# Hybrid decoder layer on eight cores: z products around the last logits, the softplus split about the softmax, projections in order D0 A0 D1 A1, third norm in four steps

## The chip, the cores and the metric

One Trainium2 chip, all 8 cores; each core computes its own 64 of the 512 tokens and nothing is exchanged between them. Each core has TensorE (matmuls; the profile shows its weight loads apart as PEld), VectorE (DVE), ScalarE (ACT), GpSimd (POOL) and SyncE (SP), which here only issues transfers. The metric is the device time in microseconds of the slowest core. PSUM has 8 banks of 512 float32 columns, the tile `ps` in the code.

## The reference

Float32 throughout, sequence 512, width 1024, one layer:

```python
n1 = modulate(rmsnorm(h, g_ffn1[l]), sh1, sc1)
h = h + 0.5 * gt1[:, None, :] * swiglu(n1, w1_ffn1[l], w3_ffn1[l], w2_ffn1[l])
n = modulate(rmsnorm(h, g_mix[l]), sh2, sc2)
proj = n @ w_in[l]
q_sb, k_sb, v_sb, q_d, k_d, v_d, q_i, k_i, w_i = jnp.split(proj, SPLIT_POINTS, axis=-1)
y_sb = stick_breaking_attention(heads(q_sb, 8), heads(k_sb, 8), heads(v_sb, 8))
y_d = dsa_attention(q_d, k_d, v_d, heads(q_i, 8), k_i, w_i)
y_sb = y_sb.reshape(B, S, W_SB) @ w_proj_sb[l]
y_d = y_d.reshape(B, S, W_DSA) @ w_proj_dsa[l]
gates = jax.nn.sigmoid(n @ w_gate[l] + b_gate[l])
g_sb, g_d = jnp.split(gates, 2, axis=-1)
mixed = (g_sb * y_sb + g_d * y_d) @ w_out[l]
h = h + gt2[:, None, :] * mixed
n3 = modulate(rmsnorm(h, g_ffn2[l]), sh3, sc3)
h = h + 0.5 * gt3[:, None, :] * swiglu(n3, w1_ffn2[l], w3_ffn2[l], w2_ffn2[l])
```

The stick-breaking mixer (A) takes z = q.k / 8 for strictly earlier keys and weights value s by exp(log_sigmoid(z_s) + sum over later keys j of log_sigmoid(-z_j)). Softplus(z) = -log_sigmoid(-z). The sparse mixer (D) norms q_d and k_d and has a softmax over the top 128 keys of an indexer, with a slope by distance.

## The kernel before

A core turns the sequence so that its own 64 tokens are the last. The first FFN and the keys and values are computed for all 512 tokens, the queries, gates, projections and the second FFN for the 64 own tokens only. One program per engine is written out by hand, with semaphores between them; on each engine the order in the code is the order of the work.

**Weights.** From the mixers on, weights come as 60 units v = 0 to 59 of 1 MB (128 partitions x 2048 float32): X, V0, query units QI, QS, QD, keys K (2), values V1, gates G (8), projections PS (2, mixer A) and PD (2, mixer D), output O (4), second FFN up U (22) and down D (11). They go into 19 slots. SyncE issues them in order of v (`load`, L337); load v waits with `spent(u)` until TensorE has used the unit u that was in its slot (semaphore `w_used`), and for a slot that overlays other data also for a join: z products, turned weights, suffix sums, outputs. `USED` (L63) must list the units in the order in which TensorE uses them; `SLOT_OF` and `FREED_BY` follow from it. Units 30 to 33 (U+3 to U+6) wait for V1 to be used and 34 to 37 for V1 and a join; all later ones stand behind these in SyncE's order. A weight unit is used in halves (`own_half`, L1271) of 2 x 2 products that write 64 partitions each, the two side by side; a float32 product is two records in the profile.

**The mixers' middle.** VectorE picks the top 128 keys in 16 rounds of max and replace (L933, L935), makes `far` (L979, L981) and adds it to the logits that TensorE made (`add_far`, L988), takes the minimum (`least`, L993), ScalarE takes Exp with the sum (L655), VectorE normalises (L1004, L1006), TensorE turns the weights (`turn_weights`, L1373), VectorE copies them to pT (L1013). The logits of heads pairs t = 0, 1, 2 exist early; bank 0 is used twice, so `logits(3)` waits for the first `add_far` (lg_done 1). After it TensorE runs `z_blocks` (L1359) into banks 1, 2, 5, 6, for key blocks 3, 2 and then 1, 0, with the causal mask added by one bf16 product (L1362); `z_done` counts the two calls. Softplus of z for two blocks is Abs, Exp, Ln(1 + x) on ScalarE (L661, L664, L666) and max(z, 0) + that on VectorE (L970); it is then split into a rounded part and a rest (L669, L976), whose suffix sums TensorE adds into z (L1402, L1404), and ScalarE takes Exp (L676). `values(1, 0)` and `values(1, 1)` (L1219 to L1221) make the second half of the A values from V1; bank 4, which the first writes, has to be read before by `add_bias(1)` (L959, gate_done 2).

**Projections and residual.** `group(V_PD, ...)` and so on multiply the two mixers' outputs: D0, D1, then A0, A1 (columns 0 to 255 and 256 to 511 of each token half). VectorE multiplies each with its gate and adds (L1020, L1024, L1026, semaphore mg), `turn_merged` turns each half, ScalarE copies it (L692), and two `group`s with O follow. Their results go over `stage` (ScalarE, L610) and `turn_out` (TensorE) to VectorE, which scales them (L1038), adds them to `h_own` (L1041) and multiplies by the norm's coefficient (L1043); ScalarE squares (L699), VectorE sums (L1045), TensorE sums over partitions (L1453), ScalarE takes the root (L701), VectorE the reciprocal (L1047), the product with it (L1051) and the shift (L1055, `n2_step`). The second FFN's first group waits for n2_step 6 and 7. `gate_turned` (L1439) and `h_turned` (L1449) are turns whose results are needed only at the end. The 11 pairs of U and the 22 halves of D close the kernel.

Of the kernel before, what the change touches and what calls it, by code (L numbers as in the profile page):

```python
# [19 lines left out]
ACT = mybir.ActivationFunctionType  # L20
# [4 lines left out]
P = 128  # L25
# [37 lines left out]
USED = [*range(V_K), *range(V_G, V_G + 4), V_K, *range(V_G + 4, V_PS), V_K + 1, V_V1, V_PD, V_PD + 1, V_PS, V_PS + 1,  # L63
# [38 lines left out]
def layer_kernel(nc, columns, xT, ada_head, ada_rest, first_up, up1, down1, xw, gate_bias, stream, out):  # L102
    ctx = ExitStack()
    with ctx:
# [369 lines left out]
        def _(act):  # L474
# [178 lines left out]
            for t in range(NT):  # L653
                act.wait_ge(lg_min, t + 1)
                a.activation(logit[:, t, :], logit[:, t, :], ACT.Exp, bias=negmax[:, t:t + 1], scale=-1.0,  # L655
                             accum_out=psum_p[:, t:t + 1]).then_inc(p_exp, 1)

            for c in range(2):
# [7 lines left out]
                a.activation(sp[:, two, :], sp[:, two, :], ACT.Ln, bias=1.0).then_inc(sp_step, 1)  # L666
            for c, two in enumerate((slice(2, 4), slice(0, 2))):
                act.wait_ge(sp_done, 2 * c + 2)
                a.activation(sp_hi[c][:], sp[:, two, :], ACT.Copy).then_inc(sp_hi_done, 1)  # L669
# [25 lines left out]
            for c in range(2):  # L695
                m = slice(4 * c, 4 * c + 4)
                to_stage(c, V_O + 2 * c + 2, 4 + 3 * c, 0)
# [17 lines left out]
        def _(dve):  # L715
# [285 lines left out]
            least(NT - 1)  # L1001
            for t in range(NT):
# [4 lines left out]
            softplus(0)  # L1007
# [13 lines left out]
            for c in range(2):  # L1021
                d = slice(c * 256, (c + 1) * 256)
                dve.wait_ge(*spent(V_PS + c))
                v.tensor_tensor(mixed[:, d], gates[0][:, d], ps[:, 5 + c, 0:256], ALU.mult).then_inc(gated, 1)  # L1024
                dve.wait_ge(gated, 3 + c)
# [23 lines left out]
            for c in range(2):  # L1049
                m = slice(4 * c, 4 * c + 4)  # L1050
                v.tensor_tensor(own_x[:, m, :], own_x[:, m, :], std[:].unsqueeze(1).to_broadcast([P, 4, OWN]),  # L1051
                                ALU.mult).then_inc(n2_step, 1)
            for c in range(2):
                dve.wait_ge(n2_step, 4 + c)
                v.tensor_tensor(four(own_n, c), four(own_x, c), coefs(mod[:, 48:56], c), ALU.add).then_inc(n2_step, 1)  # L1055
# [19 lines left out]
        def _(pe):  # L1075
# [280 lines left out]
            def z_blocks(blocks):  # L1356
                for b in blocks:
                    for t in range(NT):
                        ins = pe.matmul(ps[:, Z_BANKS[b], t * P:(t + 1) * P], ksbT[:, t, b * P:(b + 1) * P], qsb[:, t, :],  # L1359
# [23 lines left out]
            keys(3)  # L1383
            pe.wait_ge(lg_done, 1)
            logits(NT - 1)
            pe.wait_ge(consts, 13)
            pe.wait_ge(k_done, NT)
            z_blocks((3, 2))
# [184 lines left out]
```

## Time and profile before

| | |
|---|---|
| median of 3 runs | 591.18 us (590.93 to 625.45) |
| the profiled execution, its own time | 591.6 us |
| its span, slowest core (3) | 590.1 us |
| spans of the other cores | 587.7 to 589.5 us |
| busy share of the span, core 3 | PE 95%, PEld 76%, DVE 52%, ACT 29%, POOL 13% |
| read from HBM per core | 137.7 MB, mean 234 GB/s |

All stretches and start times below are microseconds from the start of the core's span. PE is a TensorE matmul and its length is modelled, so it overlaps the next; starts are measured. The busy share is a mean over stages with different limits: the first 380 us are the first FFN, which the change does not touch; the change lies between 464 and 522 us. In a timeline row, what stands in brackets is the idle time of the engine before the row and what ended it; xN merges N instructions in a row. In a row of stretches each engine has its busy us and (xN) instructions; the last three figures are the granted TensorE clock as a share of 2.4 GHz, the busy share of the DMA engines and GB/s. Line numbers are those of the kernel before.

### The profile page before, as it was taken

To read this page: it belongs to the slowest core of one execution; us is meant where nothing else is said; L and a number is where in the kernel's file an instruction comes from. 1 tells how busy PE (TensorE), PEld (TensorE's weight loads), DVE (VectorE), ACT (ScalarE), POOL (GpSimd) and SP (SyncE) were. 2 spreads that over 40 slices of the span, in tenths; PEclk is the share of its full clock that TensorE was granted. 3 is DMA by queue.
4 is the path that set the end of the run, shared out by engine and by line. 5 is a ranking of instruction groups with operands and counts; after the bars stand their busy time and mean duration, and the time that the engine had idled before them with its cause. 6 is when DMAs were issued, how large, how long until landed. Compare 5 with 4: busy or idle time off the path is not lost.

```text
span 590.1 us, 8451 instructions; the slowest of 8 cores (587.7 to 590.1 us)
## 1 busy us (share of the span) xinstructions
PE 562.9 (95%) x3107; PEld 448.0 (76%) x3107; DVE 307.8 (52%) x484; ACT 172.0 (29%) x233; POOL 74.9 (13%) x103
## 2 busy tenths in 40 slices
PE   2799999999999999999999999999999899979996
PEld 2688888888888888888888889998667796656641
DVE  3899666776767767724113112696377860231111
ACT  5322633223223223222121123455411264220100
POOL 2000111121121121000000002487400000000000
PEclk8599999999999999999999999999999899989999
DMA  8996677887897798533545643023998949999994
GB/s 211 339 344 249 181 239 230 279 254 256 274 280 254 251 297 245 179 136 127 199 161 212 211 158 131 2 72 108 299 329 264 322 142 294 340 337 348 335 348 156
DMA packets 24520, 138.52 MB, mean 235 GB/s; under 512 B 2848, under 2 KB 3104, under 8 KB 12192
## 3 DMA queue, kind: packets, MB, share of 16 engines
q1 hardware_dynamic: 16416, 108.62, 56.0%
q0 software_dynamic: 8064, 29.36, 16.0%
q8 instruction: 25, 0.41, 0.3%
q14 instruction: 15, 0.12, 0.1%
HBM read 137.71 MB, written 0.26 MB: 234 GB/s over the span
## 4 chain that ended last, share of the span: by engine, by line
PE 85%; DMA 6%; DVE 5%; issue 2%; ACT 1%; POOL 0%; DVEq 0%; POOLq 0%; ACTq 0%; SPq 0%
PE ps L1077 19%; PE ps L1078 19%; PE ps L1079 19%; PE ps L1268 10%; DMA ring<-stream 6%; PE ps L1131 2%; PE ps L1135 2%; PE ps L1139 2%; PE ps L1219 1%; PE ps L1220 1%; PE ps L1221 1%; DVE best L933 1%; DVE score L935 1%; PE ps L1359 1%; DVE ssq L772 1%
## 5 line engine op out<-in xcount | busy, mean ns | idle before, releaser
L763 DVE TENSOR_TENSOR w_lo<-raw,w_hi 128x2048 fp32r<-128x2048 f32 x29 | 66.5, 2293 | 116.5 <-ACT w_hi L514 116.5
L1077 PE MATMUL ps<-n_hi,w_hi 128*128 128x512 f32 x312 | 121.6, 390 | 0.0
L1078 PE MATMUL ps<-n_lo,w_hi 128*128 128x512 f32 x312 | 121.4, 389 | 0.0
L1079 PE MATMUL ps<-n_hi,w_lo 128*128 128x512 f32 x296 | 115.1, 389 | 0.0
L514 ACT ACTIVATE w_hi<-raw 128x2048 fp32r<-128x2048 f32 x29 | 55.5, 1912 | 79.9 <-PE ps L1079 79.7
L1077 PE MATMUL ps<-mid,w_hi 128*128 128x512 f32 (+1 forms) x208 | 74.3, 357 | 0.0
L1079 PE MATMUL ps<-mid,w_lo 128*128 128x512 f32 (+1 forms) x208 | 74.1, 356 | 0.0
L1078 PE MATMUL ps<-mid,w_hi 128*128 128x512 f32 (+1 forms) x208 | 74.1, 356 | 0.0
L1077 PEld LDWEIGHTS ps<-n_hi,w_hi 128*128 128x128 f32 x312 | 58.6, 188 | 12.6 <-issue 0.4
L1078 PEld LDWEIGHTS ps<-n_lo,w_hi 128*128 128x128 f32 x312 | 58.6, 188 | 12.1
L720 DVE SCALAR_TENSOR_TENSOR ada_ring<-ada_ring,sc 128x1024 f32<-128x1024 f32 x56 | 66.1, 1220 | 2.1 <-DMA ada_ring<-ada_rest 2.1
L1079 PEld LDWEIGHTS ps<-n_hi,w_lo 128*128 128x128 f32 x296 | 55.6, 188 | 11.4
L430 POOL DMA_DIRECT2D ada_ring<-ada_rest x56 | 29.8, 532 | 202.8 <-DVE ada_ring L720 145.8
L1268 PE MATMUL ps<-ring,own_n 128*64 128x256 f32 x352 | 41.9, 393 | 2.4 <-DVE own_n L1055 2.4
L1077 PEld LDWEIGHTS ps<-mid,w_hi 128*128 128x128 f32 x208 | 39.3, 189 | 5.7
L1079 PEld LDWEIGHTS ps<-mid,w_lo 128*128 128x128 f32 x208 | 39.3, 189 | 5.7
L1078 PEld LDWEIGHTS ps<-mid,w_hi 128*128 128x128 f32 x208 | 39.3, 189 | 5.6
L528 ACT ACTIVATE mid<-nt 128x512 fp32r<-128x512 f32 x22 | 13.9, 635 | 82.3 <-DVE nt L805 82.3
L1268 PEld LDWEIGHTS ps<-ring,own_n 128*64 128x64 f32 x352 | 26.2, 141 | 14.3 <-issue 2.5
L523 ACT ACTIVATE nt<-ps 128x512 f32<-128x512 f32 x22 | 12.8, 588 | 59.7 <-PE ps L1079 59.6
L805 DVE TENSOR_TENSOR nt<-nt,ps 128x512 f32<-128x512 f32 x22 | 14.9, 686 | 23.8 <-PE ps L1079 23.3
L1220 PE MATMUL ps<-ring_lo,n_hi 128*128 128x256 f32 (+1 forms) x96 | 26.9, 280 | 0.0
(245 smaller groups left out, 720.8 us busy)
## 6 DMA issues: line engine op xcount, KB each, us to landing
ring<-stream SPq DMA_DIRECT2D x59, 1024.0 KB, 13.6
ada_ring<-ada_rest POOLq DMA_DIRECT2D x56, 512.0 KB, 7.7
raw<-up SPq DMA_DIRECT2D x18, 1024.0 KB, 7.2
raw<-down SPq DMA_DIRECT2D x11, 1024.0 KB, 6.1
slab<-ada_head SPq DMA_DIRECT2D x8, 1024.0 KB, 23.9
first_raw<-first_up SPq DMA_DIRECT2D x8, 512.0 KB, 22.7
h<-xT SPq DMA_DIRECT2D x4, 512.0 KB, 7.5
ring<-xw SPq DMA_DIRECT2D x1, 800.0 KB, 5.4
```

Source lines behind the costliest of these rows:

```text
L430: pool.dma_start(ada_ring[t % 4][:], ada_rest[t]).then_inc(ada_in[t % 4], 16)
L514: a.activation(w_hi[u % 2][:], raw[u % 2][:], ACT.Copy).then_inc(hi_done, 1)
L523: a.activation(nt[:, t, :], ps[:, 4 * (i % 2) + t, :], ACT.Silu).then_inc(silu_done, 1)
L528: a.activation(mid[:, 2 * i + t, 0, :], nt[:, t, :], ACT.Copy).then_inc(mid_hi_done, 1)
L720: v.scalar_tensor_tensor(out=w, in0=w, scalar=1.0, in1=sc[:], op0=ALU.mult, op1=ALU.mult, accum_out=sum_at).then_inc(done, 1)
L763: v.tensor_tensor(w_lo[u % 2][:], raw[u % 2][:], w_hi[u % 2][:].bitcast(F32), ALU.subtract).then_inc(lo_done, 1)
L805: v.tensor_tensor(nt[:, t, :], nt[:, t, :], ps[:, 4 * (i % 2) + 2 + t, :], ALU.mult).then_inc(mul_done, 1)
L1077: pe.matmul(dst, whi, xhi, start=first, stop=False, skip_group_check=True)
L1078: pe.matmul(dst, whi, xlo, start=False, stop=False, skip_group_check=True)
L1079: return pe.matmul(dst, wlo, xhi, start=False, stop=last, skip_group_check=True)
L1220: pe.matmul(dst, n_hi[:, k, tok], w[1], start=False, stop=False, skip_group_check=True)
L1268: ins = pe.matmul(dst[c * OWN:(c + 1) * OWN], x, w[c], start=first, stop=last, skip_group_check=True)
```

## The change

1. TensorE: `z_blocks((3, 2))` goes ahead of the wait for lg_done 1 and of `logits(3)`; `z_blocks((1, 0))` stays behind it. The first block of each call waits for the copied keys head pair by head pair.
2. ScalarE: the softplus passes of the first two blocks go ahead of the four softmax Exp, those of the other two stay behind them. VectorE: `softplus(0)` goes ahead of the normalisation.
3. The projections run in order D0, A0, D1, A1, with `turn_merged(0)` between D1 and A1 and `turn_merged(1)` after the first half-unit of O instead of after the second; `USED` is changed to match, which exchanges the slots 2 and 8 of four units. VectorE gates and adds per half.
4. ScalarE copies both staged halves before it squares either; TensorE does `turn_out(1)` directly after O and moves `gate_turned` behind it and `h_turned` behind the norm's sums.
5. The third norm's product and shift run in four steps of two blocks (128 columns) each, product and shift in turn, and the second FFN's first group waits for them one by one.

```diff
--- before.py
+++ after.py
@@ -60,7 +60,7 @@
 RING = 9
 
 
-USED = [*range(V_K), *range(V_G, V_G + 4), V_K, *range(V_G + 4, V_PS), V_K + 1, V_V1, V_PD, V_PD + 1, V_PS, V_PS + 1,
+USED = [*range(V_K), *range(V_G, V_G + 4), V_K, *range(V_G + 4, V_PS), V_K + 1, V_V1, V_PD, V_PS, V_PD + 1, V_PS + 1,
         *range(V_O, V_END)]
 JOINED = {V_K + 1: [(11, "used"), (14, "z")],
           V_V1: [(12, "used"), (13, "used"), (18, "used"), (10, "p"), (16, "suffix"), (17, "yd"), (15, "ysb")]}
@@ -650,12 +650,8 @@
             keys(2)
             keys(3)
 
-            for t in range(NT):
-                act.wait_ge(lg_min, t + 1)
-                a.activation(logit[:, t, :], logit[:, t, :], ACT.Exp, bias=negmax[:, t:t + 1], scale=-1.0,
-                             accum_out=psum_p[:, t:t + 1]).then_inc(p_exp, 1)
-
-            for c in range(2):
+            def softplus_steps(c):
+
                 act.wait_ge(z_done, c + 1)
                 for b in (2 - 2 * c, 3 - 2 * c):
                     a.activation(sp[:, b, :], ps[:, Z_BANKS[b], :], ACT.Abs).then_inc(sp_step, 1)
@@ -664,6 +660,13 @@
                 a.activation(sp[:, two, :], sp[:, two, :], ACT.Exp, scale=-1.0).then_inc(sp_step, 1)
                 act.wait_ge(sp_step, 4 * c + 3)
                 a.activation(sp[:, two, :], sp[:, two, :], ACT.Ln, bias=1.0).then_inc(sp_step, 1)
+
+            softplus_steps(0)
+            for t in range(NT):
+                act.wait_ge(lg_min, t + 1)
+                a.activation(logit[:, t, :], logit[:, t, :], ACT.Exp, bias=negmax[:, t:t + 1], scale=-1.0,
+                             accum_out=psum_p[:, t:t + 1]).then_inc(p_exp, 1)
+            softplus_steps(1)
             for c, two in enumerate((slice(2, 4), slice(0, 2))):
                 act.wait_ge(sp_done, 2 * c + 2)
                 a.activation(sp_hi[c][:], sp[:, two, :], ACT.Copy).then_inc(sp_hi_done, 1)
@@ -693,8 +696,9 @@
                              ps[:, 3 * c, 0:256].rearrange("p (k q) -> p k q", q=OWN), ACT.Copy).then_inc(mg_done, 1)
             a.preload_act_table(ACT.Sqrt)
             for c in range(2):
+                to_stage(c, V_O + 2 * c + 2, 4 + 3 * c, 0)
+            for c in range(2):
                 m = slice(4 * c, 4 * c + 4)
-                to_stage(c, V_O + 2 * c + 2, 4 + 3 * c, 0)
                 act.wait_ge(h2, c + 1)
                 a.activation(own_sq[:, m, :], h_own[:, m, :], ACT.Square).then_inc(sq2, 1)
             act.wait_ge(sum2, 1)
@@ -999,12 +1003,12 @@
             add_bias(1)
             add_far(NT - 1)
             least(NT - 1)
+            softplus(0)
             for t in range(NT):
                 dve.wait_ge(p_exp, t + 1)
                 v.reciprocal(pinv[:, t:t + 1], psum_p[:, t:t + 1]).then_inc(p_norm, 1)
                 dve.wait_ge(p_norm, 2 * t + 1)
                 v.tensor_scalar(logit[:, t, :], logit[:, t, :], pinv[:, t:t + 1], None, ALU.mult).then_inc(p_norm, 1)
-            softplus(0)
             softplus(1)
             softplus_lo(0)
             softplus_lo(1)
@@ -1018,11 +1022,9 @@
                 d = slice(c * 256, (c + 1) * 256)
                 dve.wait_ge(*spent(V_PD + c))
                 v.tensor_tensor(gated_d[:, d], gates[1][:, d], ps[:, (1, 7)[c], 0:256], ALU.mult).then_inc(gated, 1)
-            for c in range(2):
-                d = slice(c * 256, (c + 1) * 256)
                 dve.wait_ge(*spent(V_PS + c))
                 v.tensor_tensor(mixed[:, d], gates[0][:, d], ps[:, 5 + c, 0:256], ALU.mult).then_inc(gated, 1)
-                dve.wait_ge(gated, 3 + c)
+                dve.wait_ge(gated, 2 * c + 2)
                 v.tensor_tensor(mixed[:, d], mixed[:, d], gated_d[:, d], ALU.add).then_inc(mg, 1)
 
             def coefs(eight, c):
@@ -1046,13 +1048,13 @@
             dve.wait_ge(std2, 1)
             v.reciprocal(std[:], std[:]).then_inc(n2_step, 1)
             dve.wait_ge(n2_step, 3)
-            for c in range(2):
-                m = slice(4 * c, 4 * c + 4)
-                v.tensor_tensor(own_x[:, m, :], own_x[:, m, :], std[:].unsqueeze(1).to_broadcast([P, 4, OWN]),
+            for b in range(4):
+                m = slice(2 * b, 2 * b + 2)
+                v.tensor_tensor(own_x[:, m, :], own_x[:, m, :], std[:].unsqueeze(1).to_broadcast([P, 2, OWN]),
                                 ALU.mult).then_inc(n2_step, 1)
-            for c in range(2):
-                dve.wait_ge(n2_step, 4 + c)
-                v.tensor_tensor(four(own_n, c), four(own_x, c), coefs(mod[:, 48:56], c), ALU.add).then_inc(n2_step, 1)
+                shift = mod[:, 48:56].rearrange("p (c b) -> p b c", c=2)[:, b, :].unsqueeze(2).to_broadcast([P, 2, OWN])
+                dve.wait_ge(n2_step, 4 + 2 * b)
+                v.tensor_tensor(own_n[:, m, :], own_x[:, m, :], shift, ALU.add).then_inc(n2_step, 1)
 
             for j in range(UP_PAIRS):
                 dve.wait_ge(u_silu, j + 1)
@@ -1356,6 +1358,8 @@
             def z_blocks(blocks):
                 for b in blocks:
                     for t in range(NT):
+                        if b == blocks[0]:
+                            pe.wait_ge(k_done, t + 1)
                         ins = pe.matmul(ps[:, Z_BANKS[b], t * P:(t + 1) * P], ksbT[:, t, b * P:(b + 1) * P], qsb[:, t, :],
                                         start=t == 0, stop=False, skip_group_check=True)
                     if b == NB - 1:
@@ -1381,11 +1385,10 @@
             group(V_G + 4, 4, 4, 0, n_own)
             group(V_G + 6, 4, 4, 256, n_own)
             keys(3)
+            pe.wait_ge(consts, 13)
+            z_blocks((3, 2))
             pe.wait_ge(lg_done, 1)
             logits(NT - 1)
-            pe.wait_ge(consts, 13)
-            pe.wait_ge(k_done, NT)
-            z_blocks((3, 2))
             z_blocks((1, 0))
             pe.wait_ge(gate_done, 2)
             values(1, 0)
@@ -1418,10 +1421,9 @@
             ins.then_inc(ysb_mm, 1)
             pe.wait_ge(yd_done, 2)
             group(V_PD, 2, 1, 0, yd_own)
-            group(V_PD + 1, 2, 7, 0, yd_own)
             pe.wait_ge(ysb_done, 2)
             group(V_PS, 2, 5, 0, ysb_own)
-            group(V_PS + 1, 2, 6, 0, ysb_own)
+            group(V_PD + 1, 2, 7, 0, yd_own)
 
             def turn_merged(c):
                 pe.wait_ge(mg, c + 1)
@@ -1432,26 +1434,25 @@
                 turn(stage[:, c, :], 5 + c, 0, o_turned)
 
             turn_merged(0)
-            group(V_O, 4, 4, 0, mg_own, lambda k: (mg_done, k // 4 + 1), {2: lambda: turn_merged(1)})
+            group(V_PS + 1, 2, 6, 0, ysb_own)
+            group(V_O, 4, 4, 0, mg_own, lambda k: (mg_done, k // 4 + 1), {1: lambda: turn_merged(1)})
             group(V_O + 2, 4, 7, 0, mg_own, None, {3: lambda: turn_out(0)})
+            turn_out(1)
             for m in range(KD):
                 b, c = m // 2, m % 2
                 ins = pe.matmul(ps[c * OWN:(c + 1) * OWN, 4, b * P:(b + 1) * P],
                                 half_gate[:, 1, 4 * c + b:4 * c + b + 1].to_broadcast([P, OWN]), ident[:], start=b == 0,
                                 stop=b == 3, skip_group_check=True)
             ins.then_inc(gate_turned, 1)
-            turn_out(1)
             for c in range(2):
-                if c:
-                    pe.wait_ge(h2, 2)
-                    for m in range(KD):
-                        b, n = m // 2, m % 2
-                        ins = pe.matmul(ps[n * OWN:(n + 1) * OWN, 3, b * P:(b + 1) * P], h_own[:, m, :],
-                                        ident[:], start=b == 0, stop=b == 3, skip_group_check=True)
-                    ins.then_inc(h_turned, 1)
                 pe.wait_ge(sq2_sum, c + 1)
                 ins = pe.matmul(ps[:, 0, 0:OWN], share[:], sq_sum[:, c, :], start=c == 0, stop=c == 1, skip_group_check=True)
             ins.then_inc(sum2, 1)
+            for m in range(KD):
+                b, n = m // 2, m % 2
+                ins = pe.matmul(ps[n * OWN:(n + 1) * OWN, 3, b * P:(b + 1) * P], h_own[:, m, :],
+                                ident[:], start=b == 0, stop=b == 3, skip_group_check=True)
+            ins.then_inc(h_turned, 1)
 
 
             def turn_middle(j):
@@ -1466,7 +1467,7 @@
             for j in range(UP_PAIRS):
                 if j >= 2:
                     pe.wait_ge(u_mul, j - 1)
-                group(V_U + 2 * j, 4, j % 2, 0, own_n, (lambda k: (n2_step, 6 + k // 4)) if j == 0 else None)
+                group(V_U + 2 * j, 4, j % 2, 0, own_n, (lambda k: (n2_step, 5 + 2 * (k // 2))) if j == 0 else None)
                 if j:
                     turn_middle(j - 1)
```

## Rows read from the trace of the kernel before

**Rows 1.** The cores: span in us and mean granted TensorE clock.

```profile
core 0: 588.0 us, clock 0.994
...
core 3: 590.1 us, clock 0.980
```

**Rows 2.** TensorE near the end, timeline, core 3: start, duration, instruction, idle before.

```profile
581.60 1.94 PE L1268 MATMUL ps<-ring,mid_own 128*64 128x512 f32 x8 [0.30 <-DMA ring<-stream]
584.09 1.94 PE L1268 MATMUL ps<-ring,mid_own 128*64 128x512 f32 x8 [0.55 <-DMA ring<-stream]
```

**Rows 3.** The same stretch on core 0, timeline of TensorE.

```profile
566.56 17.39 PE L1268 MATMUL ps<-ring,mid_own 128*64 128x512 f32 x80
```

**Rows 4.** Stretches, core 3: busy by engine; clock, DMA share, GB/s.

```profile
467.72:471.13 3.41, 3.41 (x18) 3.26 (x17) 3.31 (x6) 2.23 (x6) 0.00 (x0) 0.50 1.00 329
478.80:486.70 7.90, 7.90 (x65) 7.73 (x64) 6.03 (x8) 3.24 (x5) 0.00 (x0) 1.00 0.00 1
486.70:583.50 96.80, 91.81 (x683) 54.15 (x681) 16.22 (x42) 16.65 (x33) 0.00 (x0) 0.98 0.97 326
```

**Rows 5.** Load issued when V1 is spent, timeline of SyncE's queue, core 3.

```profile
485.05 0.33 SPq L351 DMA_DIRECT2D ring<-stream  x1
```

**Rows 6.** TensorE from last logits to end of V1, timeline, core 3.

```profile
466.48 0.47 PE L1352 MATMUL ps<-kd_hi,qd 128*128 128x512 f32 x1 [2.22 <-DVE logit L988]
...
467.02 1.27 PE L1359 MATMUL ps<-qsb,ksbT 128*128 128x128 f32 x8
...
472.36 0.36 PE L1219 MATMUL ps<-w_hi,n_hi 128*128 128x256 f32 x1
...
478.19 1.04 PE L1373 MATMUL ps<-ident,logit 128*128 128x128 f32 x8
...
484.81 1.04 PE L1373 MATMUL ps<-ident,logit 128*128 128x128 f32 x8
```

**Rows 7.** TensorE on core 6, timeline: z products, V1, second FFN.

```profile
467.41 1.05 PE L1359 MATMUL ps<-qsb,ksbT 128*128 128x128 f32 x8
...
471.11 0.36 PE L1219 MATMUL ps<-w_hi,n_hi 128*128 128x256 f32 x1
...
520.72 9.91 PE L1268 MATMUL ps<-ring,own_n 128*64 128x256 f32 x64 [2.41 <-DVE own_n L1055]
```

**Rows 8.** VectorE around the last logits, timeline, core 3.

```profile
469.35 0.68 DVE L959 TENSOR_TENSOR gates<-ps,gates 128x512 f32<-128x512 f32 x1
...
470.79 0.69 DVE L993 TENSOR_REDUCE negmax<-logit 128x1 f32<-128x512 f32 x1
...
471.65 0.48 DVE L1006 TENSOR_SCALAR logit<-logit,pinv 128x512 f32<-128x512 f32 x1
...
475.78 1.29 DVE L970 SCALAR_TENSOR_TENSOR sp<-ps,sp 128x512 f32<-128x512 f32 x2 [1.64 <-ACT sp L666]
```

**Rows 9.** ScalarE around the softmax and the softplus, timeline, core 3.

```profile
464.36 0.60 ACT L642 ACTIVATE ksbT<-ps 128x512 f32<-128x512 f32 x1 [13.48 <-PE ps L1079]
...
469.78 0.71 ACT L655 ACTIVATE logit<-logit,negmax 128x512 f32<-128x512 f32 x1
...
472.30 1.07 ACT L661 ACTIVATE sp<-ps 128x512 f32<-128x512 f32 x2
...
474.61 1.06 ACT L666 ACTIVATE sp<-sp 128x1024 f32<-128x1024 f32 x1
```

**Rows 10.** TensorE at the output projection and after the third norm, timeline, core 3.

```profile
508.85 4.54 PE L1268 MATMUL ps<-ring,mg_own 128*64 128x256 f32 x40 [0.63 <-ACT mg_own L692]
...
521.39 8.81 PE L1268 MATMUL ps<-ring,own_n 128*64 128x256 f32 x64 [2.42 <-DVE own_n L1055]
```

**Rows 11.** VectorE at the gates and at the third norm, timeline, core 3.

```profile
505.55 0.43 DVE L1026 TENSOR_TENSOR mixed<-mixed,gated_d 128x256 f32<-128x256 f32 x1
...
516.26 0.42 DVE L1038 TENSOR_TENSOR own_t<-ps,mod 128x256 f32<-128x256 f32 x1 [0.24 <-PE ps L1292]
...
520.15 0.76 DVE L1051 TENSOR_TENSOR own_x<-own_x,std 128x256 f32<-128x256 f32 x2
```

## The prediction, made before the changed kernel ran

> **What bounds the kernel now.** I read the spans of the cores first: core 3 sets the time with 590.1 us, core 0 is 2.1 us shorter [rows 1]. The profiled execution took 591.6 us, so 1.5 us lie around the span; the median of the three runs, 591.18, is 0.4 us lower. Sums are made on core 3's span, and 1.5 - 0.4 = 1.1 us are added to compare with the median.
>
> Next the end of the timeline of TensorE. On core 3 its last two groups of eight matmuls wait 0.30 and 0.55 us for a weight load [rows 2]; on core 0 the same work runs as one block of 80 without a wait [rows 3]. The chain of waits puts a 34 us transfer in front of the last group, but that is the queue ahead of it. So at the end two paths are nearly level: the products of the second FFN in order, and the stream of weights, which is 0.85 us behind on the slowest core.
>
> Then the stretches. From 478.8 to 486.7 the DMA engines move nothing (1 GB/s), from 486.7 to 583.5 they are busy 97% at 326 GB/s [rows 4]. What is late at the end was decided in that hole. The hole ends because the load in slot 0 is issued at 485.05 [rows 5], when the last product with V1 is done: 30 of the 60 units of 1 MB come behind it in SyncE's order. The 1.65 us from 485.05 to 486.7 is its start. After it, enough slots are free that it never runs dry again. **So a microsecond by which V1 is spent earlier is a microsecond off the weight path, and what is saved behind V1 on TensorE alone is worth at most the 0.85 us by which that path is ahead, and then only if the stream follows.**
>
> **Step 1, z products around the last logits.** TensorE finishes the last keys at 464.26 and then idles 2.22 us until the first masked logits exist [rows 6]. It then does the last logits, 0.54 us (466.48 to 467.02), z products from 467.02 to 472.36, and starts V1's values [rows 6]. Part of that was slow: the granted clock is 0.50 of 2.4 GHz from 467.72 to 471.13, after that idle time [rows 4]. Core 6 did the same products without a fall in 467.41 to 471.11, 3.70 us [rows 7]. Half of them and the mask product now go ahead of the logits: 16 of 32 records at about 3.70 / 33 plus a mask of 0.22, say 2.0, leaving 1.7 us. The fourth head's product waits for the copy of the last keys, 464.36 + 0.60 = 464.96 [rows 9], so they end at about 466.4, the logits at 466.95, and the other z products at 468.7.
>
> V1's values also wait for the second gate's bias, though, which VectorE ends at 469.35 + 0.68 = 470.03 [rows 8]; with 0.13 us to pass it on they start at 470.16 instead of 472.36. **That is 2.2 us, not the 3.7 us that the z products give; the other 1.5 us become a pause of TensorE that ends on VectorE.** VectorE's part ahead of this is not touched. Bounds: where the clock had not fallen, as on core 6, z took 1.6 us less before, so 0.6 us are gained; the top is 2.2, since VectorE is not faster. I take 2.2, the slowest core being one that fell. Slot 14 is freed by the z products too, now at 468.7; but the engines had other loads until the hole began at 478.8, 6 us after the old end of the products, so this is worth nothing.
>
> **Step 2, the softplus split about the softmax.** ScalarE's first half (two Abs, Exp, Ln) took 3.37 us (472.30 to 474.61 + 1.06) [rows 9]. It may start when the first z products are done, 466.5, and end at 469.9. Behind it on ScalarE wait the four softmax exponentials: the third began at 469.78 and the last ended by 472.3; three at 0.71 us [rows 9] now fill 469.9 to 472.0, and the last, whose minimum is there at 470.79 + 0.69 = 471.48 [rows 8], ends at 472.75 instead of 472.3. On VectorE the first softplus (1.29 us [rows 8]) now stands ahead of the four normalisations: 471.4 to 472.7, then 0.67 us each, so the first weights are ready at 473.4 rather than 471.65 + 0.48 = 472.1. Who waits for them is TensorE's turn of the weights, which came 5.83 us after V1's start (478.19 against 472.36 [rows 6]) and is now due at 476.0. 2.6 us of cover are left, so the cost is nothing; with the cover gone each microsecond would delay V1's second half and the stream by as much. The second softplus starts at 472.8 rather than 475.6, so all behind it on both engines is some 2.8 us earlier, ahead of TensorE's 2.2. Gain of step 2 on the path: 0, with the stall excluded unless my times are off by over 2.6 us.
>
> V1 then ends, turn included, 2.2 us earlier (its second turn began at 484.81 [rows 6], now 482.6), and the load of [rows 5] goes out at 482.85. All joins behind it (turned weights, suffix sums, the two outputs) move by the same 2.2.
>
> **Step 3, order D0 A0 D1 A1.** The products are the same. Two waits of 0.62 us on the turned gates (the row of 508.85 shows one of two [rows 10]) go: the first merged half is now gated while D1 runs, and its copy runs under A1. The second half is ready on VectorE about 1.05 us after A1 ends (a gate product and an addition of 0.43 each, the latter as in [rows 11], and 0.1 ahead of each) and TensorE asks for it after one unit-half of the output product, 8 x 0.1135 = 0.91 us (4.54 / 40 [rows 10]), so 0.2 us remain. Gain 1.0 us on TensorE's path. Slots 8 and 2 change places in the ring, and one release moves by a turn of 0.4 us, where ten units lie ahead in the queue: nothing. The new stage-copy order lets the second turn come 0.4 us earlier, but delays the first square by 0.3, and the second scaling, which started at 516.26 [rows 11] right behind the first sum, starts when it did: 0, bounds -0.1 and +0.3.
>
> **Step 4, third norm in four steps.** From the first multiply to the first product it takes 520.15 to 521.39, 1.24 us [rows 10, 11]. Half-width operations are not in the trace; two of 256 columns take 0.76 in a row, 0.38 each [rows 11]. Between no saving in width (gain 0.2: one multiply fewer ahead of the first add, but a wait between them) and half (gain 0.6) I take 0.4. TensorE then asks every 0.9 us for what VectorE makes in 0.7, so no later stall.
>
> **The sum.** TensorE's path: 2.2 + 1.0 + 0 + 0.4 = 3.6 us less, and it was 0.85 us ahead. It could also get back the clock that fell after the norm (64 matmuls in 8.81 against 64 x 0.1135 = 7.26, so 1.55 us [rows 10]). The weight path: 2.2 us less, with all of steps 3 and 4 hidden behind it. The later decides: 590.1 - 2.2 = 587.9, plus 1.1 gives **589.0 us**, 0.4% less.
>
> **The rivals.**
> *TensorE sets the end* (the stream catches up). Then 590.1 - 0.85 - 3.6 = 585.65, plus 1.1: 586.8; with the clock regained 585.2. For it: core 0 has no weight waits. Against it: core 3 has them already and the stream gains 1.4 us less than TensorE. The Trainium skill ("DMA: Bandwidth & Descriptors", section on bandwidth) puts a core's share with both cores of a memory domain streaming at about 358 GB/s; an estimate by that page would shorten the 96.8 us behind the hole by 9% and make this rival true. The trace shows 326 [rows 4], and I go by it.
> *The stream gains nothing*: started earlier, it meets other traffic and runs slower, or its own rate from 486.7 on absorbs 2.2 of 97 us. Then 591.2. For it: it is busy at 97% and a loss of 2% in rate is enough.
> *Slower*: TensorE's new pause of 1.5 us before V1 lets the clock fall there. Time t at half clock on dense values costs t / 2, so above t = 4.4 us it eats the gain and the stream restarts later than now. Core 6 shows how much one fall can cost: 9.91 us for 64 matmuls, 2.65 more than 7.26 [rows 7, 10]. On V1 that gives 590.1 - 2.2 + 2.65 + 1.1 = 591.6. Against it: TensorE idled 2.22 us before and does not now.
>
> **How the numbers follow.** My forecast has 0.70, with its own range 588.2 to 589.8; TensorE's path 0.08; no gain 0.14; slower 0.08. The range 587.8 to 591.2 takes the first, the no-gain case and part of the others. The measurement tells about 2%, or 11.8 us, from no change; no case reaches it, so within 2% has 0.97, faster 0.01 and slower 0.02 for what I have not seen.
>
> **What would show it.** Right: V1's values start at 470.2 behind a wait of about 1.5 us on VectorE's bias; the clock is 1.00 through 464 to 471; the DMA hole is 5.7 us instead of 7.9; the last groups of TensorE wait for weights by 2 us or more in total, on most cores; 64 matmuls after the norm come 3 to 4 us earlier. Wrong: no weight waits at the end (TensorE's path), a hole as long as before, a wait for turned weights between V1's halves (step 2), or a clock of 0.50 during V1. It would also fail if the slowest core were one that had no fall of the clock before.

## The result: 0.35% less, with the weights' stream at the end

The changed kernel takes 589.27 us, median of nine runs (588.32 to 590.26), the kernel before 591.18 on the same chip. The ratio is 0.9965, with a 95% interval of 0.9957 to 0.9974: 1.9 us less, and within 2%. Its profiled execution took 589.17 us. In some executions of every kernel here, before and after alike, pairs of cores have a granted clock of 0.81 for 70 us or more, which adds 8 us and more; the times and cores below are those without it (undisturbed), and where a kernel had few such runs its undisturbed cores are given instead.

The cores of the changed kernel, span in us and granted clock, to be read against [rows 1]:

```profile
core 2: 584.3 us, clock 0.997
...
core 5: 587.4 us, clock 0.982
...
core 7: 587.6 us, clock 1.000
```

The slowest is now core 7, at 587.6 instead of core 3 at 590.1. TensorE on core 7 (start, duration, instruction, idle before with its releaser), first from the z products to V1's two turns:

```profile
465.25 0.83 PE L1363 MATMUL ps<-qsb,ksbT 128*128 128x128 f32 x6
...
467.62 0.47 PE L1354 MATMUL ps<-kd_hi,qd 128*128 128x512 f32 x1
...
468.16 1.95 PE L1363 MATMUL ps<-qsb,ksbT 128*128 128x128 f32 x16
471.43 0.36 PE L1221 MATMUL ps<-w_hi,n_hi 128*128 128x256 f32 x1 [1.32 <-DVE gates L963]
...
477.26 1.03 PE L1377 MATMUL ps<-ident,logit 128*128 128x128 f32 x8
...
483.88 1.04 PE L1377 MATMUL ps<-ident,logit 128*128 128x128 f32 x8
...
505.71 0.41 PE L1294 MATMUL ps<-ident,mixed 128*128 128x128 f32 x2 [0.35 <-DVE mixed L1028]
...
518.99 7.13 PE L1270 MATMUL ps<-ring,own_n 128*64 128x256 f32 x64 [0.98 <-DVE own_n L1057]
...
576.34 1.94 PE L1270 MATMUL ps<-ring,mid_own 128*64 128x512 f32 x8 [0.84 <-DMA ring<-stream]
579.19 1.94 PE L1270 MATMUL ps<-ring,mid_own 128*64 128x512 f32 x8 [0.92 <-DMA ring<-stream]
581.68 1.94 PE L1270 MATMUL ps<-ring,mid_own 128*64 128x512 f32 x8 [0.55 <-DMA ring<-stream]
```

Against [rows 6] the idle 2.22 us ahead of the last logits are gone, a pause of 1.32 us ahead of V1 has come, and it ends on VectorE's bias. V1 takes as long as before (471.43 to the second turn at 483.88 is 12.45, and 472.36 to 484.81 was 12.45). Against [rows 10] one of the two waits of 0.63 for turned gates is left over as 0.35, the pause behind the third norm is 0.98 instead of 2.42, and 64 matmuls take 7.13 instead of 8.81. At the end the waits for weights are 2.31 us in three places; on core 3 before they were 0.85 [rows 2]. Six of the eight cores now have such waits, where two had them.

The cores do not start this part together, so two cores are compared from a fixed point: VectorE's first `far`, which ends the top-k rounds and which the change does not touch. In VectorE's timeline it is this row, for core 3 of before and for core 7 of after:

```profile
464.06 0.43 DVE L979 TENSOR_SCALAR far<-score 128x512 f32<-128x512 f32 x1
```

```profile
465.20 0.43 DVE L983 TENSOR_SCALAR far<-score 128x512 f32<-128x512 f32 x1
```

V1 started 8.30 us behind it and now starts 6.23 behind it: 2.07 earlier. The end came 126.0 us behind it and now comes 122.4 behind it. Core 7 simply got there 1.1 us later than core 3 had, so 3.6 us of gain show as 2.5 in the spans. On the core that is slowest from this point, core 5 (`far` at 464.05, end at 587.4), the end is 123.35 behind, 2.7 less than before. The six cores of before that had no wait for weights all ended 124.7 behind it, core 5 and core 3 125.7 and 126.0.

Stretches of core 7 (columns as in [rows 4]: busy of PE, PEld, DVE, ACT, POOL; clock, DMA share, GB/s):

```profile
464.00:471.40 7.40, 5.94 (x42) 5.23 (x41) 6.78 (x13) 3.61 (x5) 0.00 (x0) 1.00 1.01 306
...
480.60:486.60 6.00, 6.00 (x45) 5.66 (x44) 3.44 (x5) 0.70 (x2) 0.00 (x0) 1.00 0.00 0
486.60:581.10 94.50, 89.52 (x679) 52.31 (x677) 16.65 (x45) 16.63 (x33) 0.00 (x0) 1.00 0.99 334
```

The clock is 1.00 through the z products, where [rows 4] had 0.50. The hole in the DMA traffic is 6.0 us instead of 7.9. Behind it the stream is busy at 99% to the end; it moves the same bytes at 334 instead of 326 GB/s, in 94.5 instead of 96.8 us. The hole's length hides a second change. SyncE's queue on core 7, to be read against [rows 5]:

```profile
484.12 5.87 SPq L351 DMA_DIRECT2D ring<-stream  x6
```

The first load behind V1 goes out 18.92 us behind `far` instead of 20.99, again 2.07 earlier. But the engines start 2.5 us later instead of 1.65, so the hole ends only 1.2 us earlier, and 2.3 of core 7's 3.6 us come from the shorter stream. On core 5 it is the other way round: a start 0.9 us behind the issue, and a stream as long as before.

### The profile page after: what moved, and what is told of

Read it like the earlier page. It is cut to its first block, busy times and chain, and to the rows that moved or that the text cites. A ratio compares the mean times of both kernels' runs of the same rounds, so it can differ in the third digit from the quotient of the medians.

```text
span 587.6 us, 8463 instructions; the slowest of 8 cores (584.3 to 587.6 us)
## 1 busy us (share of the span) xinstructions
PE 560.6 (95%) x3107; PEld 446.1 (76%) x3107; DVE 308.3 (52%) x488; ACT 171.7 (29%) x233; POOL 74.9 (13%) x103
## 4 chain that ended last, share of the span: by engine, by line
PE 81%; DMA 7%; DVE 6%; issue 2%; SPq 2%; ACT 1%; DVEq 0%; ACTq 0%
PE ps L1081 19%; PE ps L1079 19%; PE ps L1080 19%; PE ps L1270 9%; DMA ring<-stream 6%; PE ps L1133 2%; PE ps L1137 2%; PE ps L1141 2%; DMA h<-xT 2%; SPq L351 2%; PE ps L1221 2%; PE ps L1222 1%; PE ps L1223 1%; DVE best L937 1%; DVE score L939 1%
## 5 line engine op out<-in xcount | busy, mean ns | idle before, releaser
L1079 PE MATMUL ps<-n_hi,w_hi 128*128 128x512 f32 x312 | 121.6, 390 | 0.0
L1270 PE MATMUL ps<-ring,own_n 128*64 128x256 f32 x352 | 40.2, 382 | 1.0 <-DVE own_n L1057 1.0
```

What stands on the lines that cost most here:

```text
L1079: pe.matmul(dst, whi, xhi, start=first, stop=False, skip_group_check=True)
L1270: ins = pe.matmul(dst[c * OWN:(c + 1) * OWN], x, w[c], start=first, stop=last, skip_group_check=True)
```

## The experiments

Two theories stand. **S**, the prediction's: the stream from V1's release sets the end, so step 1 alone gives the whole gain, and what steps 3 and 4 save on TensorE is hidden. **T**: TensorE's own path is as near, and whatever is shortened shows only as far as the other allows. A third, **C**, came with the first results: the granted clock takes back what an idle time gives up.

### Step 1 alone

```diff
+                        if b == blocks[0]:
+                            pe.wait_ge(k_done, t + 1)
...
-            pe.wait_ge(lg_done, 1)
-            logits(NT - 1)
             pe.wait_ge(consts, 13)
-            pe.wait_ge(k_done, NT)
             z_blocks((3, 2))
+            pe.wait_ge(lg_done, 1)
+            logits(NT - 1)
             z_blocks((1, 0))
```

> The kernel before with step 1 alone: the z products of blocks 3 and 2 ahead of the last logits; softplus, projections, turns and norm as before. Theory S (the weight stream sets the end from V1's release on): V1's values start on VectorE's gate bias with a pause of 1.3 us, the DMA hole is 6 us and the time is that of the whole change, 589.3 (588.9 to 589.8). Theory T (TensorE's path sets the end, each part counts): 2.1 of the 3.5 us that TensorE's path lost in the whole change, so 1.1 us off, 590.1. Both: without step 2 VectorE copies the first turned weights no earlier than before, so TensorE's third turn now waits for it, 0.6 to 0.9 us, behind V1's last product.

Measured: 591.01 us, beside 591.04 for the kernel before; ratio 1.000 (0.9989 to 1.001). V1 starts at VectorE's bias as foreseen, behind a pause of 1.32, and the hole shrinks to between 4.9 and 6.2 us. No core waits for a weight at the end any more. **Step 1 does to the stream what was foreseen, and nothing to the time.** Neither S (589.3) nor T (590.1) had this. The cores show two groups:

```profile
core 1: 589.1 us, clock 0.979
core 2: 586.7 us, clock 0.996
...
core 6: 589.5 us, clock 0.993
```

TensorE on core 6 of this kernel, then a stretch of it, then core 2:

```profile
470.99 0.35 PE L1219 MATMUL ps<-w_hi,n_hi 128*128 128x256 f32 x1 [1.31 <-DVE gates L959]
...
521.03 9.90 PE L1268 MATMUL ps<-ring,own_n 128*64 128x256 f32 x64 [2.41 <-DVE own_n L1055]
...
568.08 17.39 PE L1268 MATMUL ps<-ring,mid_own 128*64 128x512 f32 x80
```

```profile
519.90:526.70 6.80, 5.67 (x28) 3.57 (x30) 1.32 (x4) 1.52 (x3) 0.00 (x0) 0.50 0.97 342
```

```profile
519.28 8.81 PE L1268 MATMUL ps<-ring,own_n 128*64 128x256 f32 x64 [2.41 <-DVE own_n L1055]
```

Behind the idle 2.41 us of the third norm the clock is at 0.50 for 6.8 us on cores 0, 1 and 6, and for 3.4 us on the other five; the first group pays 9.90 - 8.81 = 1.1 us more. Core 6 runs its last 80 matmuls without a wait: its end is TensorE's. The split holds beyond the profile: in each of the nine undisturbed runs the slowest core has a mean clock of 0.978, 0.979 or 0.993, as those with the long fall; over all runs the 59 undisturbed cores with these clocks span 587.4 to 590.1 us, the 25 with 0.984 or 0.996 586.2 to 587.5.

From V1's start to the first product behind the norm it is now 50.04 us (521.03 - 470.99), where core 3 of before had 49.03 [rows 6, 10]. That other 1.0 us is V1's second turn, late behind VectorE's copy of the weights (a wait of 0.66, and a turn 0.2 longer). So TensorE's path gained 2.07 - 1.0 = 1.07 us on five cores and 1.07 - 1.1 = 0 on three, and one of those three sets the time. From `far` to the end the five take 123.6 to 123.7 us and the three 124.5 to 124.8, where the cores of before without a weight wait took 124.7. Core 6 is the clearest: before, it had no fall at z, and from its `far` (464.45) to the first product behind the norm (520.72) it took 56.27 us; with step 1 alone it takes 56.27 again (464.76 to 521.03).

### The clock held through the norm

Step 1 as above, and bf16 products into a PSUM bank that nobody reads any more, where TensorE idles at the third norm.

```diff
+            def fill(n):
+                for _ in range(n):
+                    pe.matmul(ps[:, 7, :], ident_bf[:], strict_bf[:], start=True, stop=True, skip_group_check=True)
...
+                    fill(3)
...
+            fill(9)
```

> Step 1 alone again (e1, 591.0), with 3 and 9 bf16 products into a PSUM bank that nobody reads, in the two waits of TensorE at the third norm; they change no result. Theory C, formed after e1 (the weights were there early, and half clock for 6.8 us instead of 3.4 us in the second FFN took back 1.6 us of what step 1 gave TensorE): the clock stays at 1.00 through the norm, TensorE's path is 3.3 us shorter on the cores that fell longest, and the stream sets the end, 589.3 (588.7 to 589.8). If the clock isn't the cause: 591.0.

Measured: 587.64, 588.71 and 588.76 us in the undisturbed runs, 2.3 us under step 1 alone in the median of the three (on another chip, where the kernel before took 591.07 in its one undisturbed run). TensorE's timeline on core 6 at the norm, and on core 3 at the end:

```profile
516.86 2.11 PE L1437 MATMUL ps<-strict_bf,ident_bf 128*128 128x512 bf16 x9
519.43 7.13 PE L1268 MATMUL ps<-ring,own_n 128*64 128x256 f32 x64 [0.47 <-DVE own_n L1055]
```

```profile
578.69 1.94 PE L1268 MATMUL ps<-ring,mid_own 128*64 128x512 f32 x8 [0.82 <-DMA ring<-stream]
581.22 1.94 PE L1268 MATMUL ps<-ring,mid_own 128*64 128x512 f32 x8 [0.59 <-DMA ring<-stream]
```

The products start exactly when they did (50.03 us behind V1's start), but 64 of them take 7.13, without a fall. Now weight waits are back on three cores, the slowest (core 3) among them, and the stream is its limit again; the cores without such a wait end 122.0 to 122.2 us behind `far`. **C holds in its direction: without the falls at the norm, step 1 reaches the time of the whole change.** How much of the 2.3 us is step 1's stays open. The filler took 2.7 us from the three cores with the long fall, but also 1.65 from the five with the short one, which the kernel before has too. The filler in the kernel before, without step 1, was not run. Of step 1's 2.07 us the longer fall hid 1.1, and the late second turn the other 1.0, by the rows above.

### The change without step 1, and without step 2

```diff
-            pe.wait_ge(consts, 13)
-            z_blocks((3, 2))
             pe.wait_ge(lg_done, 1)
             logits(NT - 1)
+            pe.wait_ge(consts, 13)
+            pe.wait_ge(k_done, NT)
+            z_blocks((3, 2))
             z_blocks((1, 0))
```

> The changed kernel with z products, softplus and normalisation back in the order of before: only the projections, turns and the third norm are changed. Theory S: V1's release and the DMA hole (7.9 us) are those of before, TensorE's path is 1.4 us shorter and waits that much longer for weights at the end, 2.2 us in all instead of 0.85 on the slowest core; the time falls only where a core had no weight wait, 590.9 (590.5 to 591.3). Theory T: 1.4 us off, 589.8.

> The kernel of e2 once more (projections, turns and norm changed, z products and softplus as before), whose spans were mostly of disturbed cores. Theory S with the clock as a second term: the hole stays 6.5 to 8 us, the last groups wait 2 to 3 us for weights on the cores whose hole is longest, 590.3 (589.7 to 591.0). Theory T: 589.6 or less.

Measured: no undisturbed time in either (this kernel also has the softplus whole). The first try took 598.6 us and more in all four runs, ratio 1.014 (1.0123 to 1.0157), the second 619.9 and more in all six. Four undisturbed cores are left in the two profiles, all with 2.2 us idle ahead of the last logits. Two with the usual fall at z end at 588.2 and 586.3, with weight waits of 2.65 and 0.96 us; two others end at 587.6 and 588.2 with a fall of 6.8 at the norm and no weight waits. Either limit ends some of them, the stream behind a hole that is still 5.4 to 8.2 us long, TensorE where the clock fell for long. On TensorE's path the saving is there: three of the four have the first product behind the norm 47.5 us behind V1's start, where it was 49.03. But four cores settle no time: what the projections, the copies and the norm give the time alone stays open.

```diff
-            softplus_steps(0)
...
+            softplus_steps(0)
...
-            softplus(0)
...
+            softplus(0)
```

> The changed kernel with the softplus passes and VectorE's softplus back behind the softmax. Both theories of the stream: V1's release does not move, 589.3 as the changed kernel (589.0 to 589.7). TensorE's third turn waits 0.6 to 0.9 us for VectorE's copy, which the stream hides. If that wait counts: 590.0.

Measured: 588.70, 588.72 and 588.74 us in the three undisturbed runs of eight, ratio 0.9965 (0.9949 to 0.9981), as the whole change. TensorE at V1's second turn on core 1:

```profile
483.51 1.23 PE L1377 MATMUL ps<-ident,logit 128*128 128x128 f32 x8 [0.67 <-DVE pT L1017]
```

The turn waits for VectorE's copy, as in step 1 alone, and the products behind the norm start 48.5 us behind V1's start instead of 47.5 to 47.8. So the split is worth 0.7 to 1.0 us on TensorE's path and nothing in the time, because that path has room by then.

### Is it the stream that ends the changed kernel?

Half of the bytes of the first four units of D are not loaded, in the changed kernel and in the one before:

```diff
+                elif V_D <= v < V_D + 4:
+                    sp_q.dma_start(ring[slot][:, FRONT], stream[v - 1][:, FRONT]).then_inc(ring_in[slot], 16)
```

> The changed kernel, with the first four units of the down projection loaded only to half (the other half of each slot keeps old data, so the output is not the reference's): 2 MB less of 31, 6.2 us less stream at the measured rate, same products. Theory S (the stream sets the end): no weight waits are left and the time falls by what the slowest core waited for weights less what the clock takes back, to 587.9 (587.4 to 588.4), where TensorE's path stands. Theory T (TensorE's path set the end of the changed kernel): 589.3.

> The kernel before with the same four units of the down projection loaded to half (output not the reference's). My prediction has TensorE's path 0.85 us ahead on the slowest core and level or behind on the others: 590.7 (590.3 to 591.1). A much lower time would say that the stream was the wider bound before.

Measured on the undisturbed cores, of after and of before with less to load:

```profile
core 2: 584.1 us, clock 0.982
core 3: 584.9 us, clock 0.997
...
core 6: 583.9 us, clock 1.000
core 7: 585.4 us, clock 0.994
```

```profile
core 0: 588.1 us, clock 0.994
...
core 7: 589.5 us, clock 0.979
```

No weight waits are left in either. The changed kernel goes from at most 587.6 to at most 585.4, and from at most 123.4 us behind `far` to at most 121.6: the stream set its end. The fall is larger than expected: with the 1.5 us around the span, 585.4 is 586.9, not 587.9. The kernel before stays at 588.1 to 589.5 on its six undisturbed cores, all 124.7 to 124.8 us behind `far`, just as its six cores without a weight wait were. There the stream had set the last 1.3 us of core 3 and 1.0 of core 5, which is 0.9 us of the time, since core 6 stood at 589.2 without a wait.

Next the other way round: in the changed kernel, unit 30 is held back until the suffix sums are done. TensorE's work is unchanged.

```diff
+                    if v == V_U + 3:
+                        sp_q.wait_ge(suf_done, 1)
```

> The changed kernel with one more wait in the queue of loads: unit 30 also waits for the suffix sums, 5.5 us after V1 is spent; TensorE's, ScalarE's and VectorE's work unchanged. Theory S: the DMA hole grows to 11.5 us, no later slot is late, and the end moves by the whole of it, to 594.7 (594.0 to 595.2), all of it as weight waits in the last groups. If the stream had room: under 592.

Measured: undisturbed cores 589.4 to 592.2, holes of 10.5 to 11.9 us instead of 4.2 to 6.0. TensorE at the end of core 0:

```profile
571.97 1.94 PE L1272 MATMUL ps<-ring,mid_own 128*64 128x512 f32 x8 [1.53 <-DMA ring<-stream]
574.79 1.94 PE L1272 MATMUL ps<-ring,mid_own 128*64 128x512 f32 x8 [0.88 <-DMA ring<-stream]
...
581.35 1.94 PE L1272 MATMUL ps<-ring,mid_own 128*64 128x512 f32 x8 [1.49 <-DMA ring<-stream]
...
586.27 1.94 PE L1272 MATMUL ps<-ring,mid_own 128*64 128x512 f32 x8 [0.49 <-DMA ring<-stream]
```

The slowest undisturbed core is 4.6 us later (592.2 against 587.6), 6.14 us of waits in six places where three had 2.31. The load goes out 5.5 us later (24.46 us behind `far` instead of 18.92), so most of a late restart comes back at the end, and not all of it, as was expected (594.7; 592.2 with the 1.5 us around the span is 593.7).

### The pause on the bias taken away

The second gate's bias goes ahead of the first three minima on VectorE.

```diff
+            add_bias(1)
...
-            add_bias(1)
```

> The changed kernel with VectorE's second gate bias ahead of the three minima instead of behind them. Theory S and my account of the pause: V1's values start right behind the z products, the pause of 1.3 us goes, V1's release, the stream and TensorE's path all come 1.3 us earlier: 588.0 (587.6 to 588.5), DMA hole 4.7 us. If something else holds V1's values, or the saved time is lost behind them (the softmax, later by a bias, no longer ready for the turn, cover 1.3 us): 589.3.

> The kernel of e4 once more: gate bias ahead of the minima. Undisturbed cores ended at 581.3 to 584.8 us in its profile, where those of the changed kernel ended at 584.3 to 587.6, so 587.3 (586.7 to 588.0); no pause ahead of V1.

Measured: 587.70 us in the one undisturbed run of 12; in the profile these undisturbed cores:

```profile
core 2: 584.3 us, clock 0.982
core 3: 581.3 us, clock 1.000
core 4: 584.8 us, clock 0.982
core 5: 583.2 us, clock 0.999
```

TensorE and VectorE on core 4:

```profile
466.80 1.95 PE L1363 MATMUL ps<-qsb,ksbT 128*128 128x128 f32 x16
468.50 0.36 PE L1221 MATMUL ps<-w_hi,n_hi 128*128 128x256 f32 x1
```

```profile
467.35 0.68 DVE L963 TENSOR_TENSOR gates<-ps,gates 128x512 f32<-128x512 f32 x1
467.95 1.86 DVE L997 TENSOR_REDUCE negmax<-logit 128x1 f32<-128x512 f32 x3
```

The pause is gone; V1 starts 4.67 us behind `far` instead of 6.23. The 44 undisturbed cores over all runs have a median span of 584.3, and the 72 of the changed kernel 586.6: 2.3 us less. The other 11 runs had cores at 592 us and more (in the profiled one with a clock of 0.81 from 521 us on), so the median of all 12 is 595.4, and the ratio, with six of these included, 1.0053 (1.0016 to 1.0089). The second try has the same picture in its undisturbed cores (581.6, 583.2, 584.7 and 585.6) and no undisturbed run. This is the version that could beat both kernels, the changed one by 1.6 us in its one clean run. On this chip such cores came in 11 of its 12 runs, in 9 of 25 of the kernel before, 3 of 12 of step 1 alone, 5 of 8 without the split and 4 of 4 without step 1; whether the order of work brings the 0.81 clock on stays open.

> The changed kernel itself beside the next three: 589.3 (588.7 to 589.8), weight waits at the end of the slowest core, hole 5 to 6 us.

> The kernel of e4 with 5 and 4 bf16 products that nobody reads in TensorE's two waits at the third norm. Theory C and S: no fall of the clock at the norm, TensorE's path 1.7 to 3.4 us shorter where it fell, hidden behind the stream on the slowest core, so 0 to 0.7 us better than e4 again: 587.0 (586.4 to 587.8), with weight waits on every core. If the filler products lengthen TensorE's path, e4 plus up to 0.5.

Measured: no time, since every run of this series, the kernel before's too, had two or more cores with a mean clock of 0.93 or less. Undisturbed cores: 583.6 to 586.4 for the changed kernel again; 581.9 and 583.9 for the early bias with fillers at the norm. Two cores within the 581.3 to 585.6 of the early bias alone show no further gain and exclude none.

## Why the prediction was right in size and wrong in one step

The time came out 0.3 us above the forecast and inside its own range. By its steps:

- **What bounds the kernel.** The last weights and the products in order are nearly level: right. But "the 0.85 us by which that path is ahead" was 1.3. A wait is listed from the modelled end of the row before, and rows of [rows 2] stand 2.49 us apart (581.60 to 584.09) where eight records in a block take 1.72 (15.45 / 72 x 8 [rows 3]): the wait listed as 0.55 costs 0.77. With 0.22 more for each of its two waits core 3 is 1.3 behind, as its 126.0 us behind `far` against 124.7 are; the 2.31 us of core 7 are 3.0. The stream sets the end of the changed kernel: shown by less to load (-2.2 us), a held load (+4.6 us) and the waits at the end.
- **Step 1.** V1 starts 2.07 earlier (2.2 forecast) behind a pause of 1.32 on the bias (1.5 forecast), the clock is 1.00 and the hole 6.0 us (5.7 forecast). Right. "The 1.65 us from 485.05 to 486.7 is its start" was taken as fixed, though: it was 2.5 on core 7 and 0.9 on core 5, and the stream behind it 94.5 and 97.0 us long.
- **Step 2.** "the cost is nothing" is right, the turn of the weights never waits. But its gain on the path was put at 0, and without it V1's second turn is late: 0.7 to 1.0 us of TensorE's path, needed for step 1 to count there in full.
- **Step 3.** 0.35 us of wait remain (0.2 forecast).
- **Step 4.** 518.15 to 518.99 is 0.84 us from first multiply to first product, 0.4 less than 1.24, as taken; a 128-column operation took 0.29, and the pairs follow each other every 0.60 us, so that the products never wait again.
- **The sum.** TensorE's path was forecast 3.6 shorter. On core 2, without a weight wait, it ends 121.07 us behind `far` (463.23 to 584.3), where the cores of before without one took 124.73 (core 0: 463.27 to 588.0): 3.66. With the long fall of the clock, core 6 took 121.55: 3.2.

**The step that failed** is the one the whole forecast leaned on: "a microsecond by which V1 is spent earlier is a microsecond off the weight path, and what is saved behind V1 on TensorE alone is worth at most the 0.85 us", with "all of steps 3 and 4 hidden behind it". By it step 1 alone gives 589.0. It gives 591.0. TensorE's path gained there not 2.2 but 1.07 us, and on the cores with the long fall of the clock 0. Step 1 needs the other steps, or the clock held at the norm, beside it: they bring TensorE's path from deciding to following. With all of them TensorE did get out of the way, and the stream was left as the limit. That the time then fell within 0.3 us of the forecast is in part luck. From `far` the end came 2.7 us (core 5) to 3.6 us (core 7) earlier and not 2.2, since start and rate of the stream differ from core to core; the spans show 2.5 of it and the medians 1.9, since the cores also reach this part up to 2 us apart.

The error was in the handling of the clock and, for step 1 alone, in taking V1's second turn as on time. The prediction counted the fall at z (0.50 for 3.4 us) as something that only step 1 removes, and the one behind the norm as something that TensorE's path could "also get back". The row that spoke against it was there: core 6 of before had no fall at z, and 9.91 us behind the norm instead of 8.81 [rows 7, 10]. It was read as a warning for V1 alone, where no fall came. That core also stood at 589.2 without a weight wait, on TensorE's path, where step 1 alone could do next to nothing. With the fall at z removed, the later one was longer on three cores of eight; the whole change has a long one on three (1, 4 and 6), a short one on two and none on three.

Of the rivals, that TensorE sets the end had 0.08, and it is what step 1 alone does. The Trainium skill ("DMA: Bandwidth & Descriptors", on bandwidth) gives about 358 GB/s as a core's share with both cores of a memory domain streaming, by which TensorE would have set the end of the whole change as well; the stream measured 334 there, and it did not. A pause that lets the clock fall during V1 is refuted: 1.32 us of pause, clock 1.00.

## What to carry to other kernels

Where two paths are level within a microsecond, the gain of an edit to one is the smaller of two gains, so work out what the edit alone does to the other path before calling the rest hidden, and time the parts alone. Idle time that is removed has a second price: look at the granted clock of each core behind the next idle time, because a fall that vanishes early can come back longer, as here on three cores of eight. And compare cores from a fixed point of the same core, since their starts differ by more than such an edit is worth.

## What the hardware showed that was not expected

- **In the kernel before, the falls of the clock hang together.** Seven cores have 0.50 for 3.4 us at the z products and again for 3.4 us, 54.6 us later, behind the norm (core 3: 467.7 and 522.3). Core 6, without the first, has 6.8 us there. With less to load the same kernel has five cores of the first kind and three of the second. With no fall at z (step 1 alone, the whole change) the one at the norm lasts 3.4 or 6.8 us or is absent, with the same work on each core. Nor is the tie general: without step 1 one core has the fall at z and none at the norm (core 4 of the first try), another the fall at z and 6.8 us at the norm (core 7 of the second). What chooses between them was not tried.
- **A third level.** TensorE on core 0 of the kernel with the early bias, in stretches:

```profile
521.00:530.00 9.00, 9.00 (x70) 5.33 (x66) 1.43 (x4) 0.75 (x2) 0.00 (x0) 0.82 1.00 338
530.00:560.00 30.00, 30.00 (x223) 17.60 (x220) 4.29 (x12) 2.26 (x6) 0.00 (x0) 0.81 1.00 344
```

The granted clock is 0.81 for some 70 us, and cores 0, 1, 6 and 7 of that run, which have it, end at 592.9 to 593.2 while the others end at 581.3 to 584.8. The Trainium skill ("TensorE: Matmul & The Clock Gate", Part 1) tells of a peak-current limit at 13/16, 0.81, for a whole die once three of its cores run dense matmuls; the level agrees. But all eight cores run dense matmuls here in every execution, and 0.81 comes to pairs of cores and in some executions only. When it comes differs too: in the profile of the repeated changed kernel, cores 0 and 1 were at it for 160 us near the start of the span as well, and reached `far` at 485.2, where its undisturbed cores did at 462.6 to 464.1.

- **The stream's rate differs from core to core.** From the end of the hole to the last weight the eight cores of the changed kernel take 94.2 to 97.0 us for the same bytes. A spread of 2.8 us is more than any step of the change was worth. It is not the late starters that stream longest: core 7 started 2.5 us behind the issue and took 94.5, core 5 0.9 us behind it and took 97.0.
